# Order of TensorE's work in an attention step: transposes ahead of the products with the values

## The diff under test

In each attention step, TensorE issues the transposes of quad s-2 ahead of the value products of quad s-4. The list that gives the jobs their places in the round of banks is put in the same order. No instruction is added or removed.

```diff
@@ attention_jobs: places of the jobs
-                if s >= 4:
-                    add(("V", s - 4))
                 if 0 <= s - 2 < quads:
                     for b in range(2):
                         for n in turn_jobs(s - 2, b):
                             add(("T", s - 2, n))
+                if s >= 4:
+                    add(("V", s - 4))
...
@@ attend, on TensorE
-                    if s >= 4:
-                        values(s - 4)
                     if 0 <= s - 2 < quads:
                         for b in range(2):
                             for n in turn_jobs(s - 2, b):
                                 turn(s - 2, n)
+                    if s >= 4:
+                        values(s - 4)
```

## What the kernel has to compute

```python
s = jnp.einsum('bqhd,bkhd->bhqk', q[:, q0:q1], k[:, :q1]).astype(jnp.float32) * scale
...
p = jax.nn.softmax(jnp.where(mask, s + bias, MASK_VALUE), axis=-1)
outs.append(jnp.einsum('bhqk,bkhd->bqhd', p.astype(v.dtype), v[:, :q1]))
```

## Baseline

| what | before |
|---|---|
| time, median of 3 | 1587.34 us (1584.83 to 1589.04) |
| profiled execution: time, span | 1587.91 us, 1586.1 us |
| TensorE, VectorE, ScalarE busy over the span | 1538.1, 893.6, 695.5 us |
| the same in 900 to 950 us (nsa attention), of 50 us | 49.91, 47.68, 45.78 us |
| the same in 200 to 250 us (mostly fox attention), of 50 us | 46.20, 34.83, 34.70 us |
| granted TensorE clock, 900 to 950 and 200 to 250 us | 1.00, 0.90 |
| TensorE's waits over the span, the largest | 10.9 us, on VectorE, four times |

### Profiler output for the unedited kernel

The page is one execution under the profiler, slowest core; times in us unless marked ns, Lnnn a source line. Parts: engine busy times, 40 slices in busy tenths (PEclk is TensorE's granted clock), DMA queues, the critical chain, the costliest instruction groups (busy, mean ns, idle before and its releaser), DMA issues.

```text
span 1586.1 us, 33472 instructions
## 1 busy us (share of the span) xinstructions
PE 1538.1 (97%) x14426; PEld 1268.4 (80%) x14426; DVE 893.6 (56%) x1645; ACT 695.5 (44%) x1264; POOL 120.5 (8%) x86
## 2 busy tenths in 40 slices
PE   7999999899999999999999999999999999999998
PEld 5787867779789797887887777888887888888887
DVE  3658364656474674842245997433346777777323
ACT  5543265563352633524234898523235333333222
POOL 0004000002240322402000000000000000000000
PEclk9999989999999999999999999999999999999999
DMA  6322213431010110206312000232342332323231
GB/s 221 107 80 81 95 40 104 153 106 37 26 58 11 54 37 25 60 11 148 80 54 80 2 2 7 88 107 81 107 157 68 106 98 89 107 80 106 72 123 72
DMA packets 110978, 124.40 MB, mean 78 GB/s; under 512 B 21320, under 2 KB 94664, under 8 KB 110448
## 3 DMA queue, kind: packets, MB, share of 16 engines
q1 hardware_dynamic: 107904, 114.85, 23.2%
q10 hardware_dynamic: 2928, 7.41, 1.4%
HBM read 118.04 MB, written 4.21 MB: 77 GB/s over the span
## 4 chain that ended last, share of the span: by engine, by line
PE 77%; DVE 13%; ACT 5%; issue 3%; SPq 1%; DMA 1%; POOL 0%; DVEq 0%; ACTq 0%; POOLq 0%
PE bank L802 73%; PE bank L812 4%; ACT arena L1480 3%; DVE arena L2077 2%; DVE arena L2074 2%; DVE weights_lo L2074 2%; DVE ff_c L2077 1%; ACT L1480 1%; DVE ff_c L2074 1%; DVE act_lo L2074 1%; ACT weights_hi L1480 1%; DVE arena L2081 1%; DVE ff_c L2082 1%; DVE arena L2245 1%; DMA arena<-in_c_rwkv 1%
## 5 line engine op out<-in xcount | busy, mean ns | idle before, releaser
L1480 ACT ACTIVATE arena<-bank 128x512 f32<-128x512 f32 (+3 forms) x415 | 225.3, 570 | 559.8 <-PE bank L802 533.1
L2074 DVE TENSOR_TENSOR weights_lo<-weights,weights_hi 128x1024 fp32r<-128x1024 f32 (+1 forms) x190 | 239.8, 1262 | 304.2 <-ACT weights_hi L1480 297.2
L802 PE MATMUL bank<-h_hi,weights_hi 128*128 128x512 f32 (+1 forms) x1008 | 401.6, 398 | 5.8 <-DVE weights_lo L2074 3.2
L802 PE MATMUL bank<-h_hi,weights_lo 128*128 128x512 f32 (+1 forms) x1008 | 393.8, 391 | 0.0
L802 PE MATMUL bank<-h_lo,weights_hi 128*128 128x512 f32 (+1 forms) x1008 | 393.6, 390 | 0.0
L802 PE MATMUL bank<-arena 64*64 64x64 f32 (+6 forms) x7746 | 345.0, 247 | 14.3 <-DVE arena L2077 5.9
L802 PEld LDWEIGHTS bank<-arena 64*64 64x64 f32 (+3 forms) x7746 | 281.5, 140 | 68.1 <-issue 57.1
L1480 ACT ACTIVATE weights_hi<-weights 128x1024 fp32r<-128x1024 f32 (+1 forms) x190 | 200.2, 1054 | 173.7 <-PE bank L802 170.9
L802 PEld LDWEIGHTS bank<-h_hi,weights_hi 128*128 128x128 f32 (+1 forms) x1008 | 189.8, 188 | 55.9 <-DVE weights_lo L2074 9.9
L802 PEld LDWEIGHTS bank<-h_hi,weights_lo 128*128 128x128 f32 (+1 forms) x1008 | 189.6, 188 | 40.5
L802 PEld LDWEIGHTS bank<-h_lo,weights_hi 128*128 128x128 f32 (+1 forms) x1008 | 190.1, 189 | 37.3
(11 more groups left out here) (172 smaller groups left out, 1631.6 us busy)
## 6 DMA issues: line engine op xcount, KB each, us to landing
weights<-in_w_in SPq DMA_DIRECT2D x39, 1024.0 KB, 5.4
weights<-in_ffn_up SPq DMA_DIRECT2D x22, 1024.0 KB, 5.1
weights<-in_ffn_down SPq DMA_DIRECT2D x10, 1024.0 KB, 5.0
weights<-in_w_out SPq DMA_DIRECT2D x8, 1024.0 KB, 5.1
weights<-in_w_in SPq DMA_DIRECT2D x16, 256.0 KB, 4.6
weights<-in_w_branch_rwkv SPq DMA_DIRECT2D x4, 1024.0 KB, 5.1
weights<-in_w_branch_nsa SPq DMA_DIRECT2D x4, 1024.0 KB, 5.2
weights<-in_w_in SPq DMA_DIRECT2D x5, 512.0 KB, 3.9
```

What stands on the lines that cost most here:

```text
L802: return pe.matmul(o, w, x, start=first, stop=last)
L1480: return act.activation(o, i, f, **kw)
L2074: return dve.tensor_tensor(o, a, b, op)
```

## Forecast, written ahead of the run

The prediction took TensorE to set the pace in nsa, with VectorE and ScalarE nearly full. It added 27 us for nsa and 2 to 3 for fox: 1587 + 29, about 1616 us, range 1601 to 1636.

## Timing with the edit

Change in run time: +2.6%.

The changed kernel took 1631.58 us (median of 5, 1624.83 to 1634.35) against 1589.04 us (median of 5) for the kernel before, timed beside it: ratio 1.0262, 95% interval 1.0245 to 1.0279, or 42.5 us more.

The account below looks back on a forecast made before the run.

Parts of the forecast that it names:

- TensorE sets the pace: In nsa attention, TensorE was said to run without a gap in the chain, 15.12 us a round of four steps.
- almost no slack on the other two engines: In nsa attention, VectorE was busy for 47.68 of 50 us and ScalarE for 45.78.
- transposes taken earlier gain nothing: In the attention steps, ScalarE copies the transposes out only behind its exponentials, so issuing them earlier was to bring no gain.
- the new bank places tie the knot: In nsa attention, TensorE's jobs were to claim banks that ScalarE's late copies release; no separate size given.
- the three claims on late copies: Value products of the 256-wide quad, narrow transposes and next wide scores were to claim banks that ScalarE's late copies release.
- The loop of one round: Four nsa steps: summed durations of 18.4 us, about 19 with hand-offs, against 15.1 before; 3.9 more a round.
- the middle: Part of the nsa round: VectorE's finish and factors 0.6 us, four scalings 1.7, then last transposes 0.6.
- nsa: The attention stage chiefly affected: about 6.8 rounds at 3.9 us more each, 27 us.
- Fox: The other attention stage, with one full round and more slack: 2 to 3 us more.
- A lower granted clock: Already 0.90 in fox, it could add to the forecast time; no size given.

## Review

### Why the prediction was right

The forecast was 1616 us, between 1601 and 1636, and slower; the kernel took 1631.58 us against 1589.04.

The main cause: with the transposes ahead of them, the products with the values end later in TensorE's queue, and two other queues have a wait for them ahead of work that the loop needs. ScalarE waits for them before its exponentials (and the copies of the transposes stand behind those); VectorE waits for them and adds them up before it scales the next probabilities. TensorE then waits for the copies, through the banks, and for the scalings. With ScalarE's wait put behind its exponentials the changed kernel took 1606.1 us, and with VectorE's addition put behind its scaling as well 1588.7 us, no different from the kernel before (1588.4 us), though TensorE's order and the bank places were still the changed ones.

The Trainium skill, page "PSUM — Partial Sum Buffer", section "Engine vs sequencer instructions", calls the queues of ScalarE and VectorE strict FIFO. The traces agree: in the changed kernel both stood idle for 23.6 and 22.3 of 80 us behind a wait for TensorE, and moving those waits in the program brought the time back.

Point by point:

- That TensorE sets the pace, but with almost no slack on the other two engines, was right: nearly all of the lost time is new waits, with ScalarE's and VectorE's durations unchanged (the 384-wide exponential 604 ns before, 603 after).
- That transposes taken earlier gain nothing, since ScalarE copies them only behind its exponentials, was right as far as the time of the whole goes. The same order with the two waits moved costs nothing either, and gains nothing.
- That the new bank places tie the knot was half right. With the new places alone, TensorE's order as before, the kernel took 1613.4 us; but with TensorE's new order and the old places it took 1625.4 us. The places are a second way to lose, and no condition of the first. Of the three claims on late copies that the prediction named, the list of jobs makes only that of the 256-wide quad's products new; the second job of the 256-wide quad's transposes and the wide scores claimed such banks before the change, too.
- The loop of one round, 18.4 us of durations and about 19 with hand-offs, was the sized term, and was short: the measured rounds were 19.83 us at full clock and 21.10 us where the granted clock fell. The part that was wrong is the middle: I led it over VectorE's finish, factors and scalings (2.3 us) to the last transposes, 2.9 us with these. In the trace it goes over ScalarE once more, four 256-wide exponentials and the copy that frees the bank of the wide quad's third transpose, 2.57 us and then 1.06 us of transposes, 3.8 us with the hand-offs. VectorE's addition and scaling stood on the chain where only the bank places were changed and where ScalarE's wait was cleared; in the changed kernel moving VectorE's part alone was worth nothing (1630.9 us).
- So nsa cost 35.7 us in the profiled execution where 27 were forecast. Fox was forecast at 2 to 3 us; its last products began 2.6 us later, from a start 0.5 us later, so it cost about 2.1 us.
- A lower granted clock was named without a size. In nsa it added 5.0 us: the six rounds from 888.82 us on took 19.83 us three times, 21.10 us twice and 22.32 us once. So some 31 of the 35.7 us are left for the loop that was forecast at 27. The granted clock of 0.50 that the profiled execution also shows from 470 to 480 us is not shown to come from the change, since the kernel with only TensorE's order changed ran at 1.00 there and still took 1625.4 us.

The whole change took 6.2 us more than the kernel with only TensorE's order changed (1631.58 against 1625.36 us, 42.5 and 37.6 us above the kernel before timed beside each). That difference goes with the granted clock, averaged over the span. Of the whole change's five executions three had 0.983 or 0.984 and took 1631.58 to 1634.35 us, two had 0.988 and took 1624.83 and 1626.58 us; the four of the other kernel had 0.985 to 0.989 and took 1623.55 to 1629.30 us. At a like clock no difference is shown. Why the whole change got the lower clock more often stays open.

### What to carry to other kernels

Before you reorder one engine's queue, list every wait for the job that moves back, on all engines, and look at what stands behind each wait in its queue: that work is delayed too, whether it needs the job or not. A wait belongs directly ahead of the first instruction that needs it (here the copies, which overwrite what the products read, and not the exponentials). If buffers rotate in the order of the jobs, a reordering also changes who waits for whose buffer: move the two apart in an experiment, and clear several waits together, since the second shows its cost only once the first is gone.

### What the runs showed of the hardware

From 888.82 us on, the granted clock fell in every other round of the changed kernel's nsa attention, each time where TensorE had just been short of work. Windows of 1 us of the changed kernel, TensorE alone: window, its length, busy us (instructions), granted clock, DMA share, GB/s.

```profile
943.00:944.00 1.00, 0.05 (x1) 1.00 0.03 8
944.00:945.00 1.00, 1.00 (x6) 0.55 0.00 0
945.00:946.00 1.00, 1.00 (x10) 0.50 0.00 0
946.00:947.00 1.00, 1.00 (x4) 0.50 0.00 0
947.00:948.00 1.00, 1.00 (x6) 0.75 0.00 0
948.00:949.00 1.00, 1.00 (x8) 1.00 0.00 0
```

Behind the gap at 943 us the clock was down to half, 1.2 in place of 2.4 GHz, for some 3.4 us. The gaps alone do not say when it falls: one round earlier TensorE had waited just as long ahead of the same transposes (0.68 us at 922 and 1.19 us at 924 us, against 0.69 and 1.19 us at 942 and 944 us), and the clock stayed at 1.00. The rounds in which it fell once were 21.10 us, the one in which it fell twice 22.32 us, the others 19.83 us. In the changed kernel with ScalarE's wait moved behind its exponentials, where no wait of TensorE from 890 to 970 us was longer than 0.7 us (1.2 us in the changed kernel), it stayed at 1.00 through nsa. So a TensorE that runs short of work can lose more than the time for which it idles, here 1.27 us in a round with one fall. The Trainium skill, page "TensorE: Matmul & The Clock Gate", section "Part 1: The HAM clock gate", says that the gate has only a half and a full setting; the windows agree, with 0.50 and 1.00 and mixtures only where a window holds both.

Busy times show only part of the loss. Over the span ScalarE's and VectorE's moved by 2 us at most (695.5 to 696.9 and 893.6 to 895.6 us). TensorE's rose by 12.2 us in a kernel with the same instructions; the other 31.5 of the 43.7 us are idle time of TensorE. The half clock can account for the 12.2 us: half of the 10 us from 470 to 480 us and half of some 3.4 us at each of the four falls in nsa make 11.8 us, an estimate from the granted clock of these windows.
